# A fused encoder layer: the tail in groups of two tiles

## The edit

The square sums of both norms go to one small tile `ss`, in which group g holds the first-norm sums of tiles 2g and 2g+1 and the final-norm sums of tiles 2g-6 and 2g-5. One add, one square root and one reciprocal serve the four columns (p_s). The lags of all steps behind the first square shrink. p is transposed for all tiles ahead of the pipeline, and the transposes of the normalised tile alternate between two PSUM banks. The division by 1024 goes into the square's scale. Some tiles of the arena change place.

```diff
--- before.py
+++ after.py
@@ -1249,20 +1249,25 @@
         A.top = W_OFF[1]
         wpp_b = A.alloc((2, 1024), BF16)
         pbf = A.alloc((16, 256), BF16)
-        pT = [A.alloc((2, 128), BF16) for _ in range(2)]
+        pT = A.alloc((32, 128), BF16)
+        yt = [A.alloc((1024,), F32)]
+        assert A.top <= W_OFF[1] + 24576
+        A.top = W_OFF[2]
+        yt += [A.alloc((1024,), F32) for _ in range(2)]
+        ss = A.alloc((11, 4), F32)
+        b_ss = [Buf("ss%d" % i) for i in range(11)]
+        junk5 = A.alloc((1024,), BF16)
         xn4 = [A.alloc((1024,), BF16) for _ in range(2)]
         hT3 = [A.alloc((8, 128), BF16) for _ in range(2)]
-        assert A.top <= W_OFF[1] + 24576
-        A.top = W_OFF[2]
-        yt = [A.alloc((1024,), F32) for _ in range(3)]
         sgm = [A.alloc((512,), F32) for _ in range(2)]
         assert A.top <= XHI_OFF
         b_wpg, b_wpp, b_gple, b_pbf = Buf("wpg"), Buf("wpp"), Buf("gple"), Buf("pbf")
-        b_pT = [Buf("pT0"), Buf("pT1")]
+        b_pT = Buf("pT")
         b_yg = [Buf("yg%d" % t) for t in range(16)]
         b_xn4 = [Buf("xn4_0"), Buf("xn4_1")]
         b_hT3 = [Buf("hT3_0"), Buf("hT3_1")]
         b_sgm = [Buf("sgm0"), Buf("sgm1")]
+        b_junk5 = Buf("junk5")
         b_yt = [Buf("yt%d" % i) for i in range(3)]
         b_st4f = [Buf("st4f%d" % t) for t in range(16)]
         part = []
@@ -1364,44 +1369,51 @@
                 bounds_check=bnd_dst, oob_is_err=False, compute_op=ALU.add),
                 reads=b_y2, writes=[b_yg[t]] + b_x1[t])
 
-        for i in range(16 + 3):
-            if i < 16:
-                p_g(i, 0)
-            if i >= 3:
-                p_g(i - 3, 1)
+        for t in range(19):
+            if t < 16:
+                p_g(t, 0)
+            if t >= 3:
+                p_g(t - 3, 1)
+        for q in range(4):
+            for i in range(8):
+                S.op("pe", lambda e, i=i, q=q: e.transpose(
+                    out=psb16(q % 2)[:, 128 * i:128 * (i + 1)], in_=pbf[:, 4 * q + i // 2, 128 * (i % 2):128 * (i % 2 + 1)],
+                    identity=ident_b), reads=[b_pbf, b_ident], writes=[b_ps[q % 2]])
+            S.op("act", lambda e, q=q: e.copy(out=pT[:, 8 * q:8 * q + 8, :],
+                                              in_=psb16(q % 2).rearrange("p (c t) -> p c t", c=8)),
+                 reads=[b_ps[q % 2]], writes=[b_pT])
+        S.op("dve", lambda e: e.memset(ss, 1.0), writes=b_ss)
 
         def p_c(t):
-            S.op("act", lambda e: e.activation(out=junk4, in_=X1[t], func=AF.Square,
-                                               accum_out=st4[:, 0, t:t + 1]),
-                 reads=b_x1[t], writes=[b_junk4, b_st4[t]])
-            if t % 4 == 3:
-                sl_ = slice(t - 3, t + 1)
-                rstd_ops(st4[:, 0, sl_], st4[:, 1, sl_], st4[:, 2, sl_], 1024, b_st4[sl_])
+            S.op("act", lambda e: e.activation(out=junk5, in_=X1[t], func=AF.Square, scale=1.0 / 32,
+                                               accum_out=ss[:, t // 2, t % 2:t % 2 + 1]),
+                 reads=b_x1[t], writes=[b_junk5, b_ss[t // 2]])
+
+        def p_s(i):
+            if i % 2:
+                b, x = [b_ss[i // 2]], ss[:, i // 2, :]
+                S.op("dve", lambda e: e.tensor_scalar(out=x, in0=x, scalar1=EPS, scalar2=None, op0=ALU.add),
+                     reads=b, writes=b)
+                S.op("act", lambda e: e.activation(out=x, in_=x, func=AF.Sqrt), reads=b, writes=b)
+                S.op("dve", lambda e: e.reciprocal(out=x, in_=x), reads=b, writes=b)
 
         def p_n(t):
             s = t % 2
             S.op("dve", lambda e: e.scalar_tensor_tensor(
-                out=xn4[s], in0=X1[t], scalar=st4[:, 2, t:t + 1], in1=gple, op0=ALU.mult, op1=ALU.mult),
-                reads=b_x1[t] + [b_st4[t], b_gple], writes=[b_xn4[s]])
+                out=xn4[s], in0=X1[t], scalar=ss[:, t // 2, t % 2:t % 2 + 1], in1=gple, op0=ALU.mult, op1=ALU.mult),
+                reads=b_x1[t] + [b_ss[t // 2], b_gple], writes=[b_xn4[s]])
 
         def p_t(t):
             s = t % 2
             for k in range(8):
                 S.op("pe", lambda e, k=k: e.transpose(
-                    out=psb16(0)[:, 128 * k:128 * (k + 1)], in_=xn4[s][:, 128 * k:128 * (k + 1)],
-                    identity=ident_b), reads=[b_xn4[s], b_ident], writes=[b_ps[0]])
-            for c in range(2):
-                S.op("pe", lambda e, c=c: e.transpose(
-                    out=psb16(1)[:, 128 * c:128 * (c + 1)], in_=pbf[:, t, 128 * c:128 * (c + 1)],
-                    identity=ident_b), reads=[b_pbf, b_ident], writes=[b_ps[1]])
+                    out=psb16(s)[:, 128 * k:128 * (k + 1)], in_=xn4[s][:, 128 * k:128 * (k + 1)],
+                    identity=ident_b), reads=[b_xn4[s], b_ident], writes=[b_ps[s]])
 
         def p_e(t):
             s = t % 2
-            S.op("act", lambda e: e.copy(out=hT3[s], in_=psb16(0).rearrange("p (k t) -> p k t", k=8)),
-                 reads=[b_ps[0]], writes=[b_hT3[s]])
-            S.op("act", lambda e: e.copy(
-                out=pT[s], in_=psb16(1)[:, 0:256].rearrange("p (c t) -> p c t", c=2)),
-                reads=[b_ps[1]], writes=[b_pT[s]])
+            S.op("act", lambda e: e.copy(out=hT3[s], in_=psb16(s).rearrange("p (k t) -> p k t", k=8)),
+                 reads=[b_ps[s]], writes=[b_hT3[s]])
 
         def p_m(t):
             s = t % 2
@@ -1419,9 +1431,9 @@
                 pbk = 6 + hf
                 for c in range(2):
                     S.op("pe", lambda e, c=c, hf=hf, pbk=pbk: e.matmul(
-                        psb(pbk), lhsT=pT[s][:, c, :], rhs=wpp_b[:, c, 512 * hf:512 * (hf + 1)],
+                        psb(pbk), lhsT=pT[:, 2 * t + c, :], rhs=wpp_b[:, c, 512 * hf:512 * (hf + 1)],
                         start=(c == 0), stop=(c == 1)),
-                        reads=[b_pT[s], b_wpp], writes=[b_ps[pbk]])
+                        reads=[b_pT, b_wpp], writes=[b_ps[pbk]])
 
         def p_a(t):
             s = t % 2
@@ -1440,27 +1452,23 @@
                     in1=sgm[hf], op=ALU.add), reads=[b_sgm[hf], b_x1[t][hf]], writes=[b_x1[t][hf]])
 
         def p_f(t):
-            S.op("act", lambda e: e.activation(out=junk4, in_=X1[t], func=AF.Square,
-                                               accum_out=st4[:, 3, t:t + 1]),
-                 reads=b_x1[t], writes=[b_junk4, b_st4f[t]])
-
-        def p_r(t):
-            if t % 4 == 3:
-                sl_ = slice(t - 3, t + 1)
-                rstd_ops(st4[:, 3, sl_], st4[:, 4, sl_], st4[:, 5, sl_], 1024, b_st4f[sl_])
+            S.op("act", lambda e: e.activation(out=junk5, in_=X1[t], func=AF.Square, scale=1.0 / 32,
+                                               accum_out=ss[:, t // 2 + 3, 2 + t % 2:3 + t % 2]),
+                 reads=b_x1[t], writes=[b_junk5, b_ss[t // 2 + 3]])
 
         def p_y(t):
             s = t % 3
             S.op("dve", lambda e: e.scalar_tensor_tensor(
-                out=yt[s], in0=X1[t], scalar=st4[:, 5, t:t + 1], in1=gfin, op0=ALU.mult, op1=ALU.mult),
-                reads=b_x1[t] + [b_st4f[t], b_gfin], writes=[b_yt[s]])
+                out=yt[s], in0=X1[t], scalar=ss[:, t // 2 + 3, 2 + t % 2:3 + t % 2], in1=gfin, op0=ALU.mult, op1=ALU.mult),
+                reads=b_x1[t] + [b_ss[t // 2 + 3], b_gfin], writes=[b_yt[s]])
             S.dma("sp", lambda e: e.dma_start(out=y[128 * t:128 * (t + 1), :], in_=yt[s]),
                   reads=[b_yt[s]], sem="d_y%d" % s)
 
-        order = ((p_e, 6), (p_a, 7), (p_m, 6), (p_t, 5), (p_d, 7), (p_q, 6), (p_n, 4), (p_c, 0), (p_f, 8), (p_y, 12), (p_r, 8))
-        for i in range(16 + 12):
-            for f_, lag_ in order:
-                if 0 <= i - lag_ < 16:
+        order = ((p_e, 4, 16), (p_a, 5, 16), (p_m, 4, 16), (p_t, 3, 16), (p_d, 5, 16), (p_q, 4, 16), (p_n, 2, 16),
+                 (p_c, 0, 16), (p_f, 6, 16), (p_s, 0, 22), (p_y, 8, 16))
+        for i in range(16 + 8):
+            for f_, lag_, n_ in order:
+                if 0 <= i - lag_ < n_:
                     f_(i - lag_)
         S.barrier()
         S.emit()
```

## The computation

```python
def rmsnorm(x, g):
    xf = x.astype(jnp.float32)
    r = lax.rsqrt(jnp.mean(xf * xf, axis=-1, keepdims=True) + EPS)
    return (xf * r).astype(x.dtype) * g
...
        x = x + hier_moe(h, ...)
        gate = jax.nn.sigmoid(rmsnorm(x, g_ple[i]) @ w_ple_gate[i])
        x = x + (p[i] @ w_ple_proj[i]) * gate
    return rmsnorm(x, g_final)
```

## The kernel as it stood

| what | value |
|---|---|
| time, median of 3 runs | 1611.6 us (1602.26 to 1611.77) |
| profiled execution: its time, and span of its slowest core | 1595.65 us, 1594.3 us |
| busy in the span: TensorE, VectorE, ScalarE | 70%, 35%, 29% |
| the first gather of the tail is issued | 1419.49 us |
| VectorE busy from 1404 to 1595 us | 81.35 us |
| ScalarE busy from 1404 to 1595 us | 87.65 us |
| ScalarE table loads in the tail | 5 at the sigmoid, 5 at the square root, 1 at the first square; 1.28 us each |
| copies of transposed p in the tail | 16, 6.0 us in all |

### Its profile

One profiled execution on the slowest core, in us unless ns is written; L12 is line 12 of the kernel. 1 busy time (PEld: TensorE's weight loads), 2 busy tenths in 40 slices (PEclk: granted clock), 3 DMA queues, 4 the chain that ended last, 5 costly groups with the idle time before them and its releaser, 6 DMA issues.

```text
span 1594.3 us, 22325 instructions; the slowest of 8 cores (1556.3 to 1594.3 us)
## 1 busy us (share of the span) xinstructions
PE 1116.2 (70%) x7835; PEld 697.6 (44%) x7835; DVE 565.6 (35%) x1017; ACT 468.6 (29%) x765; POOL 282.9 (18%) x325
## 2 busy tenths in 40 slices
PE   0668889999999886666655286757776665922784
PEld 0334434556655443344334265635565453711341
DVE  0434542545545434444433421212222111201575
ACT  0323311433423654422222021212121111203764
POOL 1211600000001000111000123313332232247200
PEclk9989999867867797777775588878888787965897
DMA  7899999999999991899998389899999899599713
GB/s 136 115 163 173 146 111 110 110 111 110 110 110 109 135 117 34 149 154 143 148 139 121 124 273 259 223 268 241 257 233 278 228 263 272 165 191 211 152 80 133
DMA packets 78836, 263.36 MB, mean 165 GB/s; under 512 B 16986, under 2 KB 23162, under 8 KB 69888
## 3 DMA queue, kind: packets, MB, share of 16 engines
q0 software_dynamic: 59440, 174.62, 71.5%
q1 hardware_dynamic: 16976, 83.05, 15.5%
q10 hardware_dynamic: 2304, 4.20, 0.8%
HBM read 347.79 MB, written 110.64 MB: 288 GB/s over the span
## 4 chain that ended last, share of the span: by engine, by line
PE 41%; DMA 36%; DVE 9%; issue 7%; ACT 4%; another core or an unknown queue 1%; POOL 1%; DVEq 0%; SPq 0%; ACTq 0%; POOLq 0%
DMA arena<-h2d,arena 15%; DMA arena<-xl 12%; PE ps L610 7%; PE ps L467 6%; DMA y<-arena 5%; PE ps L592 5%; PE ps L580 4%; PE ps L1195 4%; PE ps L1214 4%; PE ps L1411 4%; DMA arena<-y,arena 2%; PE ps L650 2%; PE ps L932 1%; DMA arena<-w_rg 1%
## 5 line engine op out<-in xcount | busy, mean ns | idle before, releaser
L596 ACT ACTIVATE arena<-ps 128x1024 bf16<-128x1024 f32 (+4 forms) x152 | 137.0, 914 | 198.3 <-PE ps L592 196.0
L467 PE MATMUL ps<-arena 128*128 128x512 bf16 (+1 forms) x760 | 176.1, 392 | 21.0 <-DVE arena L426 15.2
L1195 PE MATMUL ps<-arena 128*128 128x192 bf16 x2048 | 176.1, 247 | 1.1 <-ACT arena L1181 1.1
L1195 PEld LDWEIGHTS ps<-arena 128*128 128x128 bf16 x2048 | 171.4, 98 | 8.1 <-issue 1.3
L1214 PE MATMUL ps<-arena 128*96 128x512 bf16 x512 | 144.9, 437 | 15.4 <-DVE arena L1202 8.4
L1174 PE MATMUL ps<-arena 96*128 96x96 bf16 x512 | 37.7, 236 | 137.5 <-DMA arena<-h2d,arena 137.4
L467 PEld LDWEIGHTS ps<-arena 128*128 128x128 bf16 x760 | 75.2, 102 | 112.9 <-issue 38.4
L1227 POOL DMA_INDIRECT y<-arena x64 | 60.6, 947 | 328.5 <-ACT arena L1219 251.6
L932 PE MATMUL ps<-arena 128*128 128x512 bf16 x256 | 74.6, 457 | 57.8 <-DVE arena L926 57.8
L610 PE MATMUL ps<-arena 128*65 128x128 bf16 (+5 forms) x784 | 113.8, 268 | 0.8 <-ACT arena L596 0.8
L1214 PEld LDWEIGHTS ps<-arena 128*96 128x96 bf16 x512 | 67.6, 142 | 81.6 <-issue 59.7
(11 more groups left out here) (165 smaller groups left out, 1416.9 us busy)
## 6 DMA issues: line engine op xcount, KB each, us to landing
wbf<-wexp POOLq DMA_DIRECT2D x69, 1024.0 KB, 76.8
arena<-wbf SPq DMA_DIRECT2D x69, 1024.0 KB, 18.6
arena<-wexp POOLq DMA_DIRECT2D x27, 1024.0 KB, 28.2
arena<-xl POOLq DMA_DIRECT2D x40, 512.0 KB, 19.7
y<-arena SPq DMA_DIRECT2D x16, 512.0 KB, 2.7
arena<-w_in POOLq DMA_DIRECT2D x3, 1536.0 KB, 29.5
h2d<-arena ACTq DMA_DIRECT2D x16, 256.0 KB, 12.2
arena<-w_out POOLq DMA_DIRECT2D x1, 2048.0 KB, 60.4
```

Of the source, the lines that this page charges most:

```text
L467: S.op("pe", lambda e, k=k, pb=pb, t0=t0, n=n: e.matmul(psb(pb)[:, 0:n], lhsT=lhs_fn(k), rhs=hT[:, k, t0:t0 + n], start=(k == 0), stop=(k ...
L596: S.op("act", lambda e: e.activation(out=PT[pi][0:nk, :, 0:w], in_=ps[0:nk, sb:sb + 2, 0:w], func=AF.Exp, scale=0.125), reads=[b_ps[sb], b ...
L1195: self.T.op("pe", lambda e, k=k, f=f, bk=bk, wt=wt, c0=c0: e.matmul(psb(bk)[:, c0:c0 + CAP], lhsT=wt[sl][:, k, 128 * f:128 * (f + 1)], rhs ...
```

## Expected

The change was taken to act only on the tail, where ScalarE's program order decides when copies for the gate matmuls start. Terms 9.5 + 2 + 0 gave about 12 us of gain, so 1600 us, range 1588 to 1613.

## Measured

Faster: a run takes 0.55% less time than it did.

The changed kernel takes 1598.3 us (median of 20 runs, 1588.01 to 1615.58) against 1608.45 us before (20 runs, 1602.26 to 1631.78). The ratio is 0.9945, with a 95% interval of 0.992 to 0.997: about 9 us faster, clear of noise and under 1%. The few slow executions are left out of the ratio.

The account below looks back on a forecast made before the run.

Parts of the forecast that it names:

- The earlier start: Start of the tail, on ScalarE: tile 0's copy no longer waits behind squares of tiles 4 and 5; 9 to 10 us sooner.
- The steady pace: Tail's repeating stretch: more but shorter square-root stalls, 13.5 to 14 us for two tiles, 27 to 28 for four; no gain.
- The way to the other side: Tail: TensorE pauses bring the low clock, a pair costs 15.5 us, table loads exposed; 1618 us, slower by over 1% 0.08.
- The drain: After the last copy: the end about 2 us sooner, as two output tiles follow the last square root, not four.

## Review

### Why the prediction was right

**The size and direction.** The forecast was 12 us of gain and 1600 us, within 1% the likeliest; measured were 1598.3 us and a ratio of 0.9945 (0.992 to 0.997), about 9 us. That the time itself came within 2 us of the forecast is partly luck: the 12 us were taken from 1611.6 us, the median of three runs, and over 20 runs the kernel before takes 1608.45. The forecast gain was too large by about 3 us. The two traces give a tail that is 10.2 us shorter as a mean of 8 cores, 163.2 us against 173.4.

**The earlier start, forecast as 9 to 10 us, came as 9.9 us, and it is the main cause as far as the traces can tell.** The step was: ScalarE runs in program order, and the squares of tiles 4 and 5, each waiting for a gather, stand before the copy of tile 0; with the squares four tiles ahead of the copies instead of six, they no longer do. The first copy starts 44.5 us after the first gather before the change and 34.6 us after it (43.7 to 45.9 and 34.1 to 35.7 over the 8 cores, so the two sets do not overlap). In both kernels it starts about 0.1 us after the start of the short instruction that stands ahead of it on ScalarE: before, at 1463.46 behind the sum of tile 5's square at 1463.37; after, at 1468.92 behind a 0.21 us square root at 1468.81, which follows tile 3's square. The transposes it needs were done over 6 us earlier in both. Ahead of it the kernel before waits 3.26 and 3.81 us for the gathers of tiles 4 and 5. The 9.9 us stay: the third copy is 10.1 us sooner (60.8 us before, 50.7 after, means of 8 cores) and the last one 9.7 us sooner (149.6 and 139.9). This is read from traces. No run changed the lags alone, so it is argued, not shown, that the start by itself brings the whole gain, and that it needs groups of two.

**The steady pace, forecast as unchanged, was nearly so.** The step was: 27 to 28 us for four tiles in both, since twice as many stalls are each shorter. From the first copy to the last the 8 cores take 105.1 us before and 105.4 us after; between the third copy and the 15th, two tiles take 13.5 us before and 13.7 us after, as means of 8 cores. The stall of VectorE ahead of a reciprocal comes 11 times instead of 8 and costs 15.9 us instead of 9.6 in all, ScalarE's table loads rise from 11 to 19, each 1.28 us; on the other side VectorE's waits for the sigmoids, without the first one, fall by 8.1 us. TensorE shows that a stall is shorter. Behind the first copy, its pause ahead of the gate matmuls that follow a square root was 3.6 to 4.0 us before on the 8 cores, once in four tiles. After the change it is 2.0 to 3.5 us, once in two, and about 2.0 us in over half of the cases. These are TensorE's rows of the two kernels (start us, us, engine, line, operation, idle before and its releaser), before:

```profile
1508.90 6.36 PE L1411 MATMUL ps<-arena 128*128 128x512 bf16 x16 [3.76 <-ACT arena L1400]
...
1516.95 3.61 PE L1411 MATMUL ps<-arena 128*128 128x512 bf16 x16 [0.27 <-ACT arena L1400]
```

and after:

```profile
1513.77 5.05 PE L1423 MATMUL ps<-arena 128*128 128x512 bf16 x16 [3.04 <-ACT arena L1415]
...
1520.51 3.61 PE L1423 MATMUL ps<-arena 128*128 128x512 bf16 x16 [0.39 <-ACT arena L1415]
...
1527.43 3.61 PE L1423 MATMUL ps<-arena 128*128 128x512 bf16 x16 [1.99 <-ACT arena L1415]
```

**The way to the other side came in part, and was priced too high.** It said that TensorE's pause in each pair would put one tile of two at the low clock, 6.36 us instead of 3.61, and a pair at 15.5 us. Cores 0 to 3 of the changed kernel do show a slower stretch in nearly every pair, but mostly of 5.3 us: the clock was low for a part of it only. Cores 4 to 7 show it in about one pair of two. The windows of the changed kernel over one such stretch, on core 7 (columns: window and its length in us, then busy us and instructions of TensorE's matmuls and weight loads, VectorE, ScalarE and GpSimd, then the granted clock as a share of 2.4 GHz, the DMA share and GB/s):

```profile
1513.70:1515.70 2.00, 1.93 (x5) 0.73 (x6) 0.47 (x1) 1.99 (x3) 0.00 (x0) 0.50 1.08 256
1515.70:1518.80 3.10, 3.10 (x15) 1.32 (x14) 3.10 (x5) 2.51 (x5) 0.00 (x0) 0.84 1.05 231
1522.00:1525.00 3.00, 3.00 (x21) 1.62 (x20) 2.81 (x5) 1.66 (x5) 0.00 (x0) 1.00 0.31 123
```

After the 3.04 us pause the granted clock is 0.50, that is 1.2 GHz, and it is back at 1.00 (2.4 GHz) for the next tile. Before the change it stayed low for longer behind the pause:

```profile
1508.90:1511.90 3.00, 3.00 (x8) 1.05 (x9) 0.79 (x2) 2.97 (x5) 0.00 (x0) 0.50 0.00 0
1511.90:1515.20 3.30, 3.30 (x12) 1.26 (x11) 3.30 (x5) 1.71 (x4) 0.00 (x0) 0.61 0.02 5
```

In all, the low clock took no more than before: the gate matmuls of 16 tiles are 69.0 us before and 68.6 us after, as means of 8 cores. What it costs is seen between cores of the same kernel. Core 6 after has 64.1 us of gate matmuls and 102.1 us from the first copy to the last; core 0 has 71.4 us and 107.0 us. So 7.3 us more of matmuls go with 4.9 us more of time; that the rest hides under ScalarE's and VectorE's work is likely, not shown. A pair in the steady stretch takes (134.2 - 50.1) / 6 = 14.0 us on core 0 and (129.9 - 50.1) / 6 = 13.3 us on core 6, from the third copy to the 15th: close to the 13.5 to 14 us of the forecast, and far from 15.5. Where the clock costs most, the two kernels have the same pace at the same matmul time: 71.2 us and 107.1 us on core 5 before, 71.0 us and 106.9 us on core 2 after. Where it costs less the changed kernel is the slower one: it takes 104.5 us on core 5 with 66.7 us of matmuls, and the kernel before takes 104.5 us on core 4 with 68.5 us.

**The drain was the term that was mis-sized: 0.5 us instead of 2.** The step was: the end comes 2 us sooner as two output tiles follow the last square root, not four. It left out that the last square root itself comes later. From the last reciprocal to the end of the span it is 9.6 us instead of 11.5, so this part does give 1.9 us, but the last reciprocal comes 1.5 us later after the last copy. Also, three tiles follow it and not two, because the output of tile 13 is issued behind it in the same iteration (VectorE, timeline of the changed kernel):

```profile
1587.09 0.18 DVE L1398 RECIPROCAL arena<-arena 128x4 f32<-128x4 f32 x1 [1.68 <-ACT arena L1397]
1587.19 3.68 DVE L1461 SCALAR_TENSOR_TENSOR arena<-arena 128x1024 f32<-128x1024 f32 x3
```

And a new square root stands ahead of the last tile's sigmoid, with a table load before it and one behind it (ScalarE, same timeline):

```profile
1577.76 1.28 ACT L1397 ACT_TABLE_LOAD   x1 [1.30 <-DVE arena L1395]
...
1579.05 0.21 ACT L1397 ACTIVATE arena<-arena 128x4 f32<-128x4 f32 x1
1579.28 1.28 ACT L1442 ACT_TABLE_LOAD   x1
...
1580.57 1.09 ACT L1442 ACTIVATE arena<-ps 128x512 f32<-128x512 f32 x2
```

So that sigmoid starts 1580.57 - 1573.42 = 7.15 us after the last copy; before the change it was 1574.51 - 1570.57 = 3.94 us. Of these 3.2 us, 1.5 us are left at the last reciprocal: it starts 13.7 us after the last copy (1587.09 - 1573.42) instead of 12.2 (1582.76 - 1570.57).

**The transposes of p** cost nothing where they went: their copies end at 1436.1 us on core 7, and the first square waits for its gather until 1452.37. What their leaving the loop is worth inside the pace is not separated from the eight added table loads; only the sum of all that changed in the pace, a loss of 0.3 us, is known.

The Trainium skill, "ScalarE: Activation LUTs", section "What ACT_TABLE_LOAD costs", gives about 1283 ns for a load and about 1380 ns more for a drain. The load agrees, with 1283 ns in all 19 rows. The drain is not seen here: the square root at 1579.05 starts as its load of 1577.76 ends, and the load at 1579.28 starts as that square root ends.

### What to carry to other kernels

On an engine that runs in program order, count what stands ahead of the first instruction that another engine waits for. Work that is issued early to be ready, here squares of tiles whose data has not landed, holds up work whose data has. Smaller groups for a costly switch can pay when they come with an earlier start of the pipeline, as far as the stalls they add hide behind other work; whether the earlier start could be had without them was not measured here. In a run of 8 cores whose earlier stages scatter by more than the change is worth, measure the changed stage on each core from an event at its start, not from the span of the slowest core.

### What the runs showed of the hardware that was not expected

The length of TensorE's pause did not decide alone whether the gate matmuls behind it ran slowly. Two pauses of the changed kernel, on core 0 and on core 5 (TensorE, timeline):

```profile
1522.35 5.30 PE L1423 MATMUL ps<-arena 128*128 128x512 bf16 x16 [1.99 <-ACT arena L1415]
```

```profile
1508.84 3.61 PE L1423 MATMUL ps<-arena 128*128 128x512 bf16 x16 [2.00 <-ACT arena L1415]
```

In the first the granted clock was 0.58 over the 2.0 us from the start of the matmuls, in the second it stayed at 1.00. Two pauses of the kernel before, on core 0 and on core 1:

```profile
1528.44 3.61 PE L1411 MATMUL ps<-arena 128*128 128x512 bf16 x16 [3.70 <-ACT arena L1400]
```

```profile
1548.02 6.21 PE L1411 MATMUL ps<-arena 128*128 128x512 bf16 x16 [3.70 <-ACT arena L1400]
```

Here the granted clock was 1.00 behind the first pause and 0.50 over the first 3.0 us behind the second. What tells the cases apart is not shown. The same program thus has 64.1 us of gate matmuls on core 6 and 71.6 us on core 3.
